# Order of the matmuls in the level products and value products of a two-stack network

## The edit

`level_products` takes the groups in turn, one matmul of each, where it did all matmuls of the first group and then all of the second. It waits for the placing of both groups before the first matmul, and the first group is signalled by the last matmul but one, where it was signalled halfway. `head_values` takes heads 0 and 1 in turn (first block of both, second block of both), then heads 2 and 3. Operands, banks and the number of matmuls stay as they are. GLA uses the changed `level_products`, but not `head_values`.

```diff
@@ -473,20 +473,22 @@
                           stop=True).then_inc(*PE.tick(*events))
 
             def level_products(lv, n, pair):
+
                 lhs, rhs = (lv.k, lv.q) if n < 0 else (lv.both_t(n), lv.both_t(n))
-                for g, members, blocks in lv.of(n):
-                    i = pair[g]
-                    if n >= 0:
+                groups = lv.of(n)
+                if n >= 0:
+                    for g, _, _ in groups:
                         pe.wait_ge(*at("level_placed", lv.tag, n - 1, g))
-                    at_ = 0
-                    for b in blocks:
-                        t0 = P if n == 7 else b * P
-                        for m in members:
-                            tile, row, rows = lv.heads[m]
-                            ins = pe.matmul(banks[i][:, at_:at_ + P], lhs[row:row + rows, tile, b * P:b * P + P],
-                                            rhs[row:row + rows, tile, t0:t0 + P], start=True, stop=True)
-                            at_ += P
-                    ins.then_inc(*PE.tick(("level", lv.tag, n, g)))
+                t0 = [P if n == 7 else b * P for b in range(2)]
+                count = len(groups[0][1]) * len(groups[0][2])
+                for i in range(count):
+                    for g, members, blocks in groups:
+                        b, m = blocks[i // len(members)], members[i % len(members)]
+                        tile, row, rows = lv.heads[m]
+                        ins = pe.matmul(banks[pair[g]][:, i * P:(i + 1) * P], lhs[row:row + rows, tile, b * P:b * P + P],
+                                        rhs[row:row + rows, tile, t0[b]:t0[b] + P], start=True, stop=True)
+                        if i == count - 1:
+                            ins.then_inc(*PE.tick(("level", lv.tag, n, g)))
 
             def in_halves(l):
 
@@ -588,10 +590,17 @@
                     ins.then_inc(*PE.tick(("ret_score", l, n)))
 
                 def head_values(v_at, scores, event):
-                    for n in range(4):
-                        weighted_values(banks[6], slice(64 * (n % 2), 64 * (n % 2) + 64), (n // 2) * T,
-                                        [mix.v_tok[:, b, v_at + n * HEAD:v_at + (n + 1) * HEAD] for b in range(2)],
-                                        scores[:, n, :], (event, l, n))
+
+                    for pair in range(2):
+                        for b in range(2):
+                            for j in range(2):
+                                n, rows = 2 * pair + j, slice(64 * j, 64 * j + 64)
+                                c0, s0, s1 = (0, 0, T) if b == 0 else (P, T, TRI)
+                                ins = pe.matmul(banks[6][rows, pair * T + c0:pair * T + T],
+                                                mix.v_tok[:, b, v_at + n * HEAD:v_at + (n + 1) * HEAD],
+                                                scores[:, n, s0:s1], start=(b == 0), stop=(b == 1))
+                                if b == 1:
+                                    ins.then_inc(*PE.tick((event, l, n)))
 
                 def hgrn_values():
                     pe.wait_ge(*at("in_free", l, "tok1"))
```

## The program it belongs to

```python
cum = jnp.cumsum(log_a, axis=2)
scores = jnp.einsum('bcthk,bcshk,bctshk->bchts', q, k, decay)   # decay = exp(cum_t - cum_s), causal
o_intra = jnp.einsum('bchts,bcshv->bcthv', scores, v)
```

## The kernel as it stood

| what | value |
|---|---|
| median of 3 runs | 1852.9 us |
| the profiled execution | 1851.79 us, span 1850.0 us |
| PE (TensorE matmul) busy | 1730.0 us, 94% |
| DVE (VectorE) busy | 815.8 us, 44% |
| ACT (ScalarE) busy | 426.3 us, 23% |
| L486, level products, mixers and GLA | 408 matmul records |
| L471 and L472, value products, all callers | 160 matmul records |
| 66 to 110 us, levels of the first mixer | PE 40.84 us, DVE 34.34 us busy of 44.00 |
| 1480 to 1534 us, levels of GLA | PE 53.77 us, DVE 31.78 us busy of 54.00 |

### One profiled run, no edit

The page is one execution under the profiler, slowest core; times in us unless marked ns, Lnnn a source line. Parts: engine busy times, 40 slices in busy tenths (PEclk is TensorE's granted clock), DMA queues, the critical chain, the costliest instruction groups (busy, mean ns, idle before and its releaser), DMA issues. The chain is left out here.

```text
span 1850.0 us, 19905 instructions
## 1 busy us (share of the span) xinstructions
PE 1730.0 (94%) x7804; PEld 1196.9 (65%) x7804; DVE 815.8 (44%) x1542; ACT 426.3 (23%) x680; POOL 20.3 (1%) x23
## 2 busy tenths in 40 slices
PE   4999979999989998799999898899999899899997
PEld 4767843333367677333334587688887668688886
DVE  6765542232237665422331358476652362333301
ACT  4233311111142332111110452412201322322200
POOL 0000000000000000000000000000000000000000
PEclk9999979999999998899999999899999999999998
DMA  9456529999942655499999355377674122244240
GB/s 402 174 208 243 231 111 372 421 416 417 421 185 92 257 221 205 166 386 404 422 421 424 142 211 217 165 295 287 265 312 182 68 98 108 91 167 151 95 157 23
DMA packets 54101, 445.34 MB, mean 241 GB/s; under 512 B 6256, under 2 KB 6384, under 8 KB 6384
## 3 DMA queue, kind: packets, MB, share of 16 engines
q1 hardware_dynamic: 54000, 443.96, 60.4%
HBM read 442.89 MB, written 1.05 MB: 240 GB/s over the span
## 5 line engine op out<-in xcount | busy, mean ns | idle before, releaser
L439 PE MATMUL bank<-normed,weight_ring 128*128 128x256 f32 x1664 | 369.2, 384 | 8.0 <-ACT normed L1896 8.0
L439 PEld LDWEIGHTS bank<-normed,weight_ring 128*128 128x128 f32 x1664 | 319.2, 193 | 53.3 <-DVE normed L1222 9.1
L1267 DVE SCALAR_TENSOR_TENSOR ada_acc<-weight_ring,c_act,ada_acc 128x512 f32<-128x512 f32 x336 | 252.5, 751 | 19.1 <-DMA weight_ring<-weights 4.9
L824 PE MATMUL bank<-weight_ring,arena 128*64 128x512 f32 x1024 | 244.3, 601 | 1.7 <-DVE arena L1230 1.7
L1900 ACT ACTIVATE arena<-bank 128x512 f32<-128x512 f32 (+1 forms) x144 | 82.6, 574 | 688.1 <-PE bank L1174 151.4
L1230 DVE COPY arena<-bank 128x512 f32<-128x512 f32 (+3 forms) x136 | 78.9, 580 | 328.1 <-PE bank L744 100.1
L1896 ACT ACTIVATE arena<-bank,parameter_table 128x256 f32<-128x256 f32 (+1 forms) x182 | 101.6, 558 | 433.4 <-PE bank L439 205.1
L1222 DVE SCALAR_TENSOR_TENSOR arena<-bank,parameter_table,arena 128x255 f32<-128x255 f32 (+2 forms) x236 | 113.7, 482 | 178.0 <-ACT arena L1896 171.3
L511 PE MATMUL bank<-normed,weight_ring 128*128 128x256 f32 (+1 forms) x736 | 175.5, 394 | 9.1 <-ACT normed L1896 4.6
L511 PEld LDWEIGHTS bank<-normed,weight_ring 128*128 128x128 f32 (+1 forms) x736 | 136.8, 191 | 37.7 <-issue 6.4
L1174 PE MATMUL bank<-arena,weight_ring 128*128 128x256 f32 x704 | 154.8, 380 | 0.0
(11 more groups left out here) (154 smaller groups left out, 1503.8 us busy)
## 6 DMA issues: line engine op xcount, KB each, us to landing
weight_ring<-weights SPq DMA_DIRECT2D x310, 1024.0 KB, 9.7
weight_ring<-weights SPq DMA_DIRECT2D x43, 2048.0 KB, 9.2
weight_ring<-weights SPq DMA_DIRECT2D x16, 1408.0 KB, 6.5
parameter_table<-table SPq DMA_DIRECT2D x1, 3167.0 KB, 25.6
residual<-x_t SPq DMA_DIRECT2D x1, 1024.0 KB, 12.9
y_t<-residual SPq DMA_DIRECT2D x1, 1024.0 KB, 3.9
parameter_table<-table SPq DMA_DIRECT2D x1, 223.5 KB, 2.7
weight_ring<-weights SPq DMA_DIRECT2D x2, 32.0 KB, 17.3
```

Source lines behind the costliest of these rows:

```text
L439: ins = pe.matmul(bank[0:width, (m - m0) * T:(m - m0 + 1) * T], w[:, k, m * P:m * P + width], rhs[:, k, :], start=(k == 0), stop=(k == nk ...
L824: ins = pe.matmul(bank[64 * j:64 * j + 64, :], mo.gath[:, half, k, rows:rows + 64], wv[:, 2 * kk + j, :], start=(k == 0), stop=(k == KT - 1))
L1267: vec.scalar_tensor_tensor(out=acc, in0=w, scalar=c_act[:, c_at + k:c_at + k + 1], in1=acc, op0=ALU.mult, op1=ALU.add).then_inc(*ADA.tick( ...
```

## Forecast, written ahead of the run

The prediction took VectorE's placing to set the pace in the mixers' middle levels. It summed 1.1 us from mixer levels plus 0.4 from value products minus 0.6 in GLA to 0.9 us gained: 1852.0 us, range 1848.0 to 1855.5.

## Timing with the edit

New time over old: 1.0038, so close to no change.

The changed kernel takes 1858.49 us (median of 8 runs, 1854.22 to 1863.48), the kernel before 1851.94 us (8 runs, 1850.21 to 1853.1). The ratio is 1.0038, with a 95% interval of 1.0023 to 1.0052: slower by 6.6 us.

What follows compares the result with a forecast made beforehand.

Steps and rivals of the forecast that it cites:

- The gain of a level: Mixer levels of 16 records: row halves overlap when groups alternate, so a level lasts about 1.15 us, 0.55 less.
- the 5.5 us: Ten levels of the two mixers without a placing wait: 5.5 us saved in all, mostly becoming longer waits for VectorE.
- 1.1 us remains: Level before the placing wait: its projection ends 0.55 us earlier, ScalarE and VectorE follow; 1.1 us over two mixers.
- The step that failed: Waiting mixer levels: both groups start when the second is placed and end about when they did.
- three levels whose loads wait for the whole placing: GLA: waiting for both groups delays the weight load by 0.4 us, the matmul some 0.2; 0.6 us lost in three levels.
- 0.1 us a call: Value products in head_values: two heads overlap already, so 0.1 us gained a call, 0.4 us in all.
- The forecast of the slower side: Row halves not overlapping: first groups start 0.86 us later, 6.9 us, with GLA 7.5, so 1860.4 us; chance of slower 0.14.

## Afterwards

### Why the prediction was wrong

The scores are made in levels (-1 to 7), 8 matmuls each in two groups (4 matmuls in the last level of a mixer); VectorE places the results of a level before TensorE may use their banks again. The prediction forecast 0.9 us gained, 1852.0 us, with a range of 1848.0 to 1855.5. The change took 1858.5 us against 1851.9.

The main cause of the slower time is the wait that the new order brings: all matmuls of a level can start only when both groups of the level before are placed. With this wait alone, and every matmul in its old place, the kernel took 1860.2 us against 1852.0, ratio 1.0046 (1.0028 to 1.0065). With the wait for the last placing removed (two pairs of banks in turn in the mixers, GLA in its old order) the overlapped order took 1850.7 us. A part of that is due to the banks themselves, for the old order gained from them too: 1849.0 us, where the kernel before took 1852.7 beside it. In GLA and behind it, where nothing overlaps, the joint wait alone costs 2.5 of the 6.6 us, the same in each of four kernels that have it.

**The gain of a level.** The prediction said that the halves of the array overlap and a level of 16 matmul records takes about 1.15 us instead of 1.71. It takes 1.16. This was right, and the trace agrees with the Trainium skill, "TensorEngine Tiling (Array Packing)", section "Key Properties", by which different tiles of the array load and multiply in parallel. (The pair of records that the forecast set beside the four on two row halves, 0.65 us against 0.71, was one on a column half; the two are not quite the same work.)

**Where the gain goes.** The prediction said that VectorE paces the levels, so most of the 5.5 us turns into longer waits, and that 1.1 us remains. The direction was right: in the mixers TensorE was busy with the levels after the first for 10.4 us less and waited 5.8 us more before them. The rest was too good: with the wait for the last placing out of the way on both sides, no gain of the overlapped order could be seen (1850.7 and 1849.0 us, not clear of noise). That comparison is not clean, since the overlapped kernel also waited 3.4 us for VectorE's decays in each mixer and the other did not; what the overlap would give without that was not measured.

**The step that failed.** It was said that in the levels that wait "both groups now start when the second is placed, and end about when they did". At the full clock this holds: level 3 of the second mixer ended 1.2 us after the placing before it in the old kernel, and 1.3 us after it in the changed kernel with GpSimd's rotation started later. But before, TensorE waited 0.42 us, did half of the level, waited again, and did the other half. With the joint wait the idle time lies in one piece, and after most of these longer waits the clock fell; the prediction had no term for the clock at all. With the later rotation in both kernels the wait at level 5 of the second mixer was 2.89 instead of 1.87 us, the level took 2.08 us and ended 2.2 us after the placing instead of 1.2, and the projection after it took 5.76 instead of 3.72 us: 3 us for one level that was booked at nothing. In the run of the joint wait alone the wait at level 3 of the first mixer was 1.53 us, and the projection after it took 5.01 us instead of 3.72; at level 5 of the second mixer 3.40 us instead of 1.88, and the projection took 5.22. In the second mixer of the changed kernel the stretch of the levels took 60.80 us instead of 56.00, with the same PE busy time (53.12 and 53.18 us): the granted clock was 0.89 instead of 1.00, and the clock ate what the overlap saved. The mean clock of all runs was 0.963 for the changed kernel and 0.968 for the one before.

A granted clock of 0.89 is a mean of the two levels, 1.2 and 2.4 GHz; a projection right after such a wait ran partly at the lower one. The Trainium skill, "TensorE: Matmul & The Clock Gate", Part 1, section "What's actually happening", says that the slow clock is the default and that activity lifts it. The projections of 5.0 to 6.8 us right after many of the waits, where 3.72 us is usual, agree with it.

**A second way to the same fall.** The prediction looked at TensorE and VectorE only. In the changed kernel the projection before level 2 ends earlier, and GpSimd starts its rotation 0.2 us before the last two of three short VectorE operations for the dt decays, where it had started during the last one. The two took 1.07 and 1.53 us instead of 0.34 and 0.68, TensorE waited 1.95 us behind them, and the next projection took 6.13 us instead of 3.72. With the rotation held back until the decays are done, the wait fell to 0.36 us and the clock did not fall there, but the kernel still took 1855.9 us. The same edit moved the kernel before by 1.7 us (ratio 0.9991, 0.9982 to 1.0001), and with it on both sides the change costs 5.5 us instead of 6.6. So by the medians the collision is the smaller part, about 1 us, though this is not clear of noise. With two pairs of banks the collision was stronger, and the overlapped order was still only 1.7 us above the old order with the same banks and no collision.

**GLA.** The prediction gave 0.6 us, three levels whose loads wait for the whole placing. The levels of GLA took 1.27 us more (45.91 instead of 44.64). Of these some 0.4 us, by the starts of the levels in the two traces, are of that kind. The other 0.86 us the prediction did not have: at the second level TensorE waits for the placing with no other work beside it, and the joint wait made that 2.50 us instead of 1.65. Later, behind GLA, another 1.25 us went: the first 10 us of the second feed-forward block were granted 0.67 of the clock instead of 0.83. Windows of PE there, before and changed:
```profile
1602.00:1612.00 10.00, 9.44 (x36) 0.83 0.01 2
```
```profile
1611.50:1621.50 10.00, 9.47 (x30) 0.67 0.01 2
```
Every kernel with the joint wait in GLA shows both differences, and none of the others does (316.1 and 314.9 us for the last stretch). So the joint wait brings the second one with it; by what way a delay of 1.3 us far ahead makes the clock rise later there was not found out.

**Value products.** The prediction gave 0.1 us a call. One call took 1.45 us instead of 1.50, and with them in the old order the kernel took 1858.45 us, as the whole change. The heads overlapped already, as the prediction said.

**The forecast of the slower side.** It was tied to row halves that do not overlap: half a level lost at eight waiting levels, and 1860.4 us. The time of the change came out near it while the halves do overlap: the size of the joint wait was seen, but it was set to zero on the strength of the overlap. The run with the joint wait and the old order is the case that this forecast describes, and it took 1860.2 us. That the two agree is in part luck. By the trace the waiting levels are 3, 4, 5 and 7, and level 7 has 8 records and not 16, which makes the sum 6.0 us instead of 6.9; with the joint wait no wait was left at level 4; in the second mixer most of the 5.2 us lost in the levels were slower matmuls (4.5 us at levels 3 and 5 and their projections, against 1.71 and 3.72 us at the full clock), which the sum does not have.

### What to carry to other kernels

A new order of matmuls is also a new order of waits: list for each instruction what it now waits for, and look where short waits with work between them become one long one, since here TensorE's clock fell after most of those. In a loop that another engine paces, expect a shorter step of TensorE to come back as idle time, as more than half of it did here. If two groups must start together, give each round its own banks first, so that none waits for the emptying of the last.

### What the runs showed of the hardware

- TensorE's clock fell after waits of 1.5 to 2.0 us, and not after each: waits of 1.53 us (level 3, joint wait alone) and 1.95 us (changed kernel, before level 3) were followed by projections of 5.01 and 6.13 us, but in the kernel before one of 1.88 us in the second mixer was followed by one of 3.72, and with the change and the later rotation, waits of 1.43 and 1.53 us at levels 3 and 4 of the first mixer had no fall behind them. It also fell without a wait: in the kernel before a projection at 144.98 us took 5.41 us right behind short matmuls on 32 rows.
- VectorE slows down beside GpSimd also for tiny operations: on 8 partitions and 256 columns, 0.41 us became 1.21, 0.34 became 1.06 to 1.08, and the scan 0.68 became 1.16 to 1.53. The Trainium skill, "GPSIMD Engine Reference", section "Specifications", names VectorE instructions with two inputs in SBUF, or in a two-port mode, as those that meet GpSimd on its SBUF interfaces. That fits the first of them, `scalar_tensor_tensor`, and the scan, which both read two such inputs in the kernel; the runs do not tell the mechanism of the `tensor_scalar`.
- The column halves overlap over more than one instruction: in the old `head_values` the records of 256 columns of two heads lie within 0.66 us, although in the program the 128-column product of the first head stands between them.
